# Split projections inside the attention, and split gate and up in the experts, of a hybrid attention and mixture-of-experts layer

## What was changed

*Projections.* The projections of all branches and of the index are cut into 24 chunks of 128 columns (queries and keys, "T", two pieces of 128x512 each) and 5 of values ("V", eight pieces of 128 rows and 192 or 256 columns each). Every piece takes 8 steps of three f32r matmuls. ACT makes the leading part of weights, DVE the remainder, of 34 loads; u is split once at the start. `FILL` says how many steps are done by the end of each index step and each attention unit: PE now does pieces between units, those of a branch under the branch before it. A and D have no projection stage.

*Results.* ACT takes each T piece from PSUM as a leading part, DVE the remainder (`rest_of_piece`); SP writes them to memory ("qk_hi", "qk_lo"), values likewise. For each of 24 heads SP loads them back, stacked: 64 rows of leading part over 64 of remainder for queries, keys twice, so that two f32r matmuls of 128 rows make a score; for A and the index three parts of 32 rows lie over each other and one f32r matmul makes a score. Units now run head by head (all eight tiles of a head), and bias strips are loaded per head.

*DVE.* Scores are kept negated, so the minimum serves as the exponent's bias and the negation falls away. Top-k steps are spread over units by a table (`TOP`). C's groups are combined from transposed statistics, with POOL spreading factors and adding groups.

*Order.* In A and D a unit's transposes come in its own turn and its values a turn later, one more block of delay.

*Gates.* The branch projection is split too; branches are merged in the order C, A, D, B; the drain after each step is gone.

*Experts.* POOL writes modulated rows during the output projection and gathers those, so ACT's copy needs no modulation. ACT makes the leading part of the rows and of the block's gate and up weights (two halves); DVE the remainder of the rows and of the first half, POOL of the second; gate and up take 24 f32r matmuls. The split is made for every block, with new weights or not. x1 is read again at the end.

The diff, cut to its core:

```diff
+    for last, end in ((last_piece_of("B"), 43), (last_piece_of("C0"), 70), (last_piece_of("C1"), 102),
+                      (last_piece_of("C2"), 134), (last_piece_of("A"), 164), (len(PIECES) - 3, 173)):
+        until = 8 * (last + 1)
...
-            for name in ORDER:
-                n = PROJ[name]
-                landed(n)
-                project_T(n, 2 + KCOLS[name], name in WITH_ADA, between=pending, steps={"C0": 4, "A": 3}.get(name, 1))
-                pe.drain().then_inc(w_used, 1)
-                landed(n + 1)
-                project_V(n + 1, name, VCOLS[name], between=pending)
-                for _ in pending:
-                    pass
-                pe.drain().then_inc(w_used, 1)
...
+                    _, whi, wlo = weights(w)
+                    if CHUNKS[c][0] == "T":
+                        cols = slice(m * HALF, (m + 1) * HALF)
+                        hi, lo = uhi_r[:, k, cols], uT_r[:, k, cols]
+                        whi, wlo = whi[:, k * P:(k + 1) * P], wlo[:, k * P:(k + 1) * P]
+                        o = pb[n % 2][:]
+                        mm(o, whi, hi, start=(k == 0), stop=False)
+                        mm(o, whi, lo, start=False, stop=False)
+                        last = mm(o, wlo, hi, start=False, stop=(k == KT - 1))
+                    else:
+                        wd = sum(x[1] for x in CHUNKS[c][2])
+                        hi, lo = uhi_r[:, k, m * P:(m + 1) * P], uT_r[:, k, m * P:(m + 1) * P]
+                        whi, wlo = (x[:, k % 4 * 256:k % 4 * 256 + wd] for x in (whi, wlo))
+                        o = pb[n % 2][:, 0:wd]
+                        mm(o, hi, whi, start=(k == 0), stop=False)
+                        mm(o, hi, wlo, start=False, stop=False)
+                        last = mm(o, lo, whi, start=False, stop=(k == KT - 1))
...
+            def score(g):
+                name, h, j, k0, k1 = UNITS[g]
...
+                    if name == "A" and j % 4 == 0 and m == 0:
+                        pe.wait_ge(aq_in[j // 4], 96 * (h + 1))
+                    o = score_place(a)
+                    for c in range(k0 * P, k1 * P, HALF):
+                        wd = min(HALF, k1 * P - c)
+                        at = o[:, c - k0 * P:c - k0 * P + wd]
+                        if name == "A":
+                            last = mm(at, q_map(m)[:, j * P:(j + 1) * P], k_map(H, m)[:, c:c + wd], start=True, stop=True)
+                        else:
+                            q, (khi, klo) = q_stack(H)[:, j * P:(j + 1) * P], k_stacks(H)
+                            mm(at, q, khi[:, c:c + wd], start=True, stop=False)
...
+            for g in range(len(UNITS)):
+                if g + 2 < len(UNITS) and not A0 - 2 <= g < A0:
+                    score(g + 2)
+                if g >= A0:
+                    transpose_probs(g)
+                    if g > A0:
+                        weigh_values(g - 1)
+                else:
+                    weigh_values(g)
+                if g + 1 < A0:
+                    transpose_probs(g + 1)
+                project(FILL[N_IDX + g])
+                for kind, i in extras(g):
+                    extra(kind, i)
+                if g == A0 - 1:
...
-                for hf in range(2):
-                    for k in range(2):
-                        last = mm(pair[n % 2][hf], wbr[n % 4][:, k, :],
-                                  oT[:, b, k, hf * HALF:(hf + 1) * HALF], start=(k == 0), stop=(k == 1))
+                if n % KT == 0:
+                    pe.wait_ge(o_lo, n // KT + 1)
+                for k in range(2):
+                    whi, wlo = wb_hi[n % 4][:, k, :], wb_lo[n % 4][:, k, :]
+                    for hf in range(2):
+                        o, cols = pair[n % 2][hf], slice(hf * HALF, (hf + 1) * HALF)
+                        hi, lo = SR_r[:, 2 + k, cols], oT_r[:, slot, k, cols]
+                        mm(o, whi, hi, start=(k == 0), stop=False)
+                        mm(o, whi, lo, start=False, stop=False)
+                        last = mm(o, wlo, hi, start=False, stop=(k == 1))
...
             def gate_up(b, r, slot):
-                pe.wait_ge(e_in[r], (b // 2 + 1) * 32 if isinstance(b, int) else b * 16 + (32 - 16 * r))
-                pe.wait_ge(xt_taken, b + 1)
+                pe.wait_ge(lo_ready, b + 1 + LO0)
+                pe.wait_ge(w_split, b + 1 + SPLIT0)
                 if refill(b):
                     pe.wait_ge(ht_taken, b - 1)
                 for k in range(KT):
-                    last = mm(pb[r][:], XT[:, r, k * P:(k + 1) * P], expert_w[:, slot, k * HALF:(k + 1) * HALF],
-                              start=(k == 0), stop=(k == KT - 1))
+                    if k == 4:
+                        pe.wait_ge(w_split_pool, b + 1)
+                    hi, lo = (x[:, r, k * P:(k + 1) * P] for x in (XT_hi, XT_lo))
+                    whi, wlo = (x[r][:, k * HALF:(k + 1) * HALF] for x in (e_hi, e_lo))
+                    mm(pb[r][:], hi, whi, start=(k == 0), stop=False)
+                    mm(pb[r][:], hi, wlo, start=False, stop=False)
+                    last = mm(pb[r][:], lo, whi, start=False, stop=(k == KT - 1))
...
+            def leading_experts(b, r):
+                act.wait_ge(e_in[r], (b // 2 + 1) * 32 if isinstance(b, int) else b * 16 + (32 - 16 * r))
+                if refill(b):
+                    act.wait_ge(gu_ready, b - 1)
+                for half in range(2):
+                    fn(expert_half(e_hi[r], half), raw_half(act, b, half), ACT.Copy).then_inc(w_hi, 1)
...
             def act_block(b, r, least):
                 if least < NB - 1:
                     take_rows(b + 1, 1 - r, least + 1)
+                    leading_experts(b + 1, 1 - r)
...
+            def rest_of_experts(b, r):
+                pool.wait_ge(w_hi, count(b, 2, HI0))
+                nc.gpsimd.tensor_tensor(expert_half(e_lo[r], 1), raw_half(pool, b, 1), expert_half(e_hi[r], 1).bitcast(F32),
+                                        ALU.subtract).then_inc(w_split_pool, 1)
+
+            def pool_block(b, r, least):
+                if least < NB - 1:
+                    gather_rows(b + 1, 1 - r, least + 1)
+                rest_of_experts(b, r)
...
+            def rest_of_piece(n):
+                if is_T(n):
+                    dve.wait_ge(piece_hi, T_DONE[n])
+                    what = CHUNKS[PIECES[n][0]][1]
+                    _, hi, lo = stage(n)
+                    dst, src = in_order(lo, pb[n % 2][:], what)
+                    lead, _ = in_order(hi.bitcast(F32), pb[n % 2][:], what)
+                    v.scalar_tensor_tensor(dst, src, q_scale(what), lead, ALU.mult, ALU.subtract).then_inc(lo_ready, 1)
...
             def dve_block(b, r, least):
+                if least < NB - 1:
+                    rest_of_rows(b + 1, 1 - r)
+                    rest_of_experts(b + 1, 1 - r)
                 dve.wait_ge(gsig_ready, b + 1)
```

More of the change, by code:

```diff
@@ L14 @@
 from contextlib import ExitStack
-from itertools import islice
 import numpy as np
@@ new lines, with pieces_of_block, _top_table @@
+FILL = _fill_table()
+N_BEFORE_IDX = 8 * (N_FIRST + 2)
+def pieces_of_block(b):
+    before = FILL[b - 1] if b else N_BEFORE_IDX
+    return range(before // 8, FILL[b] // 8)
+TOP_STEPS = [(j, r) for j in range(2, NT) for r in range(TOPK // 8)]
+def _top_table():
+    out = [max(0, b - 7) for b in range(N_IDX)]
+    cost = [(j + 1) * P + 150 for j, _ in TOP_STEPS]
+    done, acc = out[-1], 0
+    total = sum(cost[done:])
+    for d in range(A0 - 1):
+        while done < len(TOP_STEPS) and acc + cost[done] <= total * (d + 1) / (A0 - 1) + 1e-6:
+            acc += cost[done]
+            done += 1
+        out.append(done)
+    return out + [len(TOP_STEPS)] * (len(UNITS) + N_IDX - len(out))
@@ L95, in build, with landed_count, q_scale @@
+def landed_count(w):
+    return 16 * sum(len(CHUNKS[LOADS[i][0]][2]) for i in range(w % 3, w + 1, 3))
+MAPS = lambda g: 2 if A0 <= g < D0 else 1
+N_MAPS = 224
+def q_scale(what):
+    return {"Aq": -32 ** -0.5, "Bq": -0.125, "C0q": -0.125, "C1q": -0.125, "C2q": -0.125, "Dq": -0.125}.get(what, 1.0)
 def build(nc, t, out, scratch):
@@ L631, in project_V @@
[L631 to L642 removed]
+            turn = nc.tensor.transpose
@@ L659, in _ @@
+            for n in range(KT):
+                turn_x(n)
+            for n in range(KT, 2 * KT):
+                project(n - KT + 1)
+                turn_x(n)
             pe.wait_ge(const_in, 16 * N_CONST)
             pe.wait_ge(lam_ops, 1)
-            mm(psT[:, HALF:HALF + 2], PT[0:32, 1, 0:P], PT[0:32, 1, P:P + 2], start=True, stop=True).then_inc(lam_sum, 1)
-            tab = tables()
-            project_T(2, 3, between=tab, steps=2)
-            for _ in tab:
-                pass
```

1835 lines of the change are left out of this document (1094 added, 741 removed).

## The program it belongs to

```
mod = silu(c) @ w_ada + b_ada                # shift, scale, gate for both halves
u = x * (1 + scale_a) + shift_a
parts = split(u @ w_in)                      # queries, keys, values of A B C D, index, gates
o_a = differential attention, dense causal, 4 heads of two maps with 32 columns
o_b = attention in a window of 128, 4 heads, with a sink per head
o_c = three dilated windows (1, 4, 16), 4 heads each, joined by their denominators
o_d = attention over the 256 keys of the highest index score per query, 4 heads
merged = sum over i of sigmoid(gate_i) * (o_i @ w_branch[i])
x = layer_norm(alpha * x + (1 + gate_a) * (merged @ w_out))
v = x * (1 + scale_f) + shift_f
y = routed_moe(v)                            # 16 experts, two per token, blocks of 128 rows
   h = silu(rows @ w_exp_gate[e]) * (rows @ w_exp_up[e]);  result = h @ w_exp_down[e]
out = layer_norm(alpha * x + (1 + gate_f) * y)
```

## Where the time went without the edit

| | us |
|---|---|
| median of 3 runs | 2429.76 |
| lowest, highest | 2425.75, 2480.77 |
| span of the profiled execution | 2493.3 |
| PE, DVE, ACT, POOL busy in it | 2219.9, 1053.8, 623.5, 267.7 |
| mean granted clock of PE | 0.860 |

### One profiled run, no edit

The page is one execution under the profiler, slowest core; times in us unless marked ns, Lnnn a source line. Parts: engine busy times, 40 slices in busy tenths (PEclk is TensorE's granted clock), DMA queues, the critical chain, the costliest instruction groups (busy, mean ns, idle before and its releaser), DMA issues. The chain is left out here.

```text
span 2493.3 us, 22069 instructions
## 1 busy us (share of the span) xinstructions
PE 2219.9 (89%) x7363; PEld 1285.3 (52%) x7364; DVE 1053.8 (42%) x2077; ACT 623.5 (25%) x1566; POOL 267.7 (11%) x246
## 2 busy tenths in 40 slices
PE   3999999998999998999997999999999659999970
PEld 2344554654746544565565777677744234444430
DVE  3089728539166276775224112222234431111127
ACT  1132241230330510453244111111101212222323
POOL 0000005005022050000041000000000010000115
PEclk9956859859779597689788999999999869999985
DMA  8240102102112021000101121212012148667524
GB/s 274 62 134 0 51 1 68 51 17 65 37 36 66 17 68 25 5 1 34 34 1 43 45 59 43 60 50 63 21 54 86 43 131 282 229 209 236 192 93 162
DMA packets 173171, 196.09 MB, mean 79 GB/s; under 512 B 21684, under 2 KB 147440, under 8 KB 172528
## 3 DMA queue, kind: packets, MB, share of 16 engines
q1 hardware_dynamic: 157032, 147.01, 19.3%
q0 software_dynamic: 7344, 26.74, 3.2%
q10 hardware_dynamic: 8704, 21.14, 2.2%
HBM read 217.35 MB, written 32.31 MB: 100 GB/s over the span
## 5 line engine op out<-in xcount | busy, mean ns | idle before, releaser
L617 PE MATMUL pb<-uT,ring 128*128 128x512 f32 x832 | 380.8, 613 | 15.0 <-ACT modT L986 10.3
L617 PEld LDWEIGHTS pb<-uT,ring 128*128 128x128 f32 x832 | 159.5, 196 | 210.6 <-issue 192.5
L940 PE MATMUL pb<-oT,qkv 128*128 x496 | 226.6, 611 | 17.0 <-DMA oT<-in_w_exp_up 16.9
L767 PE MATMUL psS<-qkv 64*128 64x256 f32 (+7 forms) x544 | 236.0, 610 | 3.3 <-ACT qkv L986 2.6
L802 PE MATMUL pb<-PT,qkv 128*64 128x128 f32 x976 | 212.0, 366 | 11.1 <-ACT PT L1076 9.7
L845 PE MATMUL psS<-uT_r,ring_r 128*128 128x512 f32 x512 | 200.4, 391 | 0.0
L802 PEld LDWEIGHTS pb<-PT,qkv 128*64 128x64 f32 x976 | 141.8, 181 | 113.2 <-ACT PT L1076 88.9
L1463 DVE CUSTOM_DVE_ANT_0 SR<-psS,strips 128x128 f32<-128x128 f32 (+7 forms) x168 | 85.0, 506 | 242.1 <-PE psS L767 173.9
L986 ACT ACTIVATE qkv<-pb 128x512 f32<-128x512 f32 (+4 forms) x102 | 48.5, 476 | 515.8 <-PE pb L617 362.6
L1335 DVE MAX8 top<-isel 128x8 f32<-128x384 f32 (+5 forms) x192 | 171.5, 893 | 6.3
L1336 DVE MATCH_REPLACE8 isel<-top,isel 128x384 f32<-128x384 f32 (+5 forms) x192 | 168.1, 875 | 0.0
(11 more groups left out here) (244 smaller groups left out, 2773.1 us busy)
## 6 DMA issues: line engine op xcount, KB each, us to landing
oT<-in_w_exp_gate SPq DMA_DIRECT2D x31, 1024.0 KB
oT<-in_w_exp_up SPq DMA_DIRECT2D x31, 1024.0 KB
isel<-in_w_exp_down SPq DMA_DIRECT2D x31, 1024.0 KB
ring<-in_w_in SPq DMA_DIRECT2D x33, 512.0 KB, 3.8
PT<-in_w_ada SPq DMA_DIRECT2D x32, 512.0 KB, 3.9
block_results<-qkv ACTq DMA_DIRECT2D x31, 512.0 KB, 4.0
ring<-in_w_in SPq DMA_DIRECT2D x15, 1024.0 KB, 5.3
shifted<-gtab SPq DMA_DIRECT2D x4, 1856.0 KB, 17.8
```

The costliest lines, as they stand in the source:

```text
L617: last = mm(o[:], ring[n % 2][:, k, c * P:(c + 1) * P], uT[:, k, hf * HALF:(hf + 1) * HALF], start=(k == 0), stop=(k == KT - 1))
L767: last = mm(score_place(name, a)[:, c - k0 * P:c - k0 * P + wd], qT[r:r + K, h // 2, j * P:(j + 1) * P], keys[r:r + K, c:c + wd], start=Tr ...
L940: last = mm(pb[r][:], XT[:, r, k * P:(k + 1) * P], expert_w[:, slot, k * HALF:(k + 1) * HALF], start=(k == 0), stop=(k == KT - 1))
```

## Forecast, written ahead of the run

TensorE was busy nearly throughout, often at a low clock, taking turns with VectorE at being full. Stage terms summed to -402 us, 2493.3 to 2091, scaled by 0.9745 to 2038; range 1940 to 2240, the forecast's own 1985 to 2110.

## On the chip

The edit saved 11.2% of the run time.

The changed kernel takes 2166.03 us (median of 4 executions, 2158.5 to 2169.3) against 2443.31 us before (4 executions, 2425.8 to 2480.8): ratio 0.888, 95% interval 0.881 to 0.895, faster. The forecast was 2038 us in a range of 1940 to 2240. The time lies in the range, but above the forecast's own range of 1985 to 2110.

What follows compares the result with a forecast made beforehand.

Steps and rivals of the forecast that it cites:

- the longer of the two sets the time: Front half: PE's and DVE's work overlap, DVE's 565 us exceeds PE's 480; 582 us with loads, 295 less.
- 17 us for loads: Front half: 5 us added for the first head's loads and 12 us where A begins.
- the second rival: Projections: narrow f32r costs as much as f32, PE's 789 us replaces 582; median 2240, chance 0.09.
- the 30.2 us for two blocks: Experts: time between down products two blocks apart with new weights, from 13.5 + 6.3 + 10.4 us.
- the bound of 470: Experts: upper bound in us, with loads of 16 us each time; the forecast took 434.
- the fourth rival: Heads' loads: the round trip through memory is exposed, about 20 us a head; median 2506, chance 0.05.
- A's estimate: Stage A: 128 us, 25 less than before, with bounds of 115 and 153.
- the step took 28: D 26 us less, and the wait before the gates 2 us less.
- scaled by 0.9745: Whole kernel: 2091 us on the profiled execution's clock turned in proportion into a median of 2038.
- the expert split hides: Rival 1, experts: the split costs no time, experts 362 us; median 1968, chance 0.17.
- the clock stays low: Rival 3, front half, A and D: PE's clock stays at 0.53, PE's 480 us become 905; median 2403, chance 0.04.
- the 10 us that the prediction named: Front half: DVE's 30 weight splits wait perhaps 1 us in a third of cases for GpSimd; outside the sum.

Runs made afterwards that it cites:

- PE relieved: Changed kernel with one of the three f32r products of each projection step left out; 2151.4 us, one execution.
- the second profile: The kernel before, run once more unchanged; 2455.6 us, one execution, with a span of 2453.7 us.
- the early loads: Changed kernel with SP loading the next block's gate and up weights ahead of the down weights, waiting only for the raw weights' split; 2042.9 us.

## Looking back

### Why the prediction was right and where it was wrong

**Front half: right in time, in part by luck.** The step "the longer of the two sets the time" gave 582 us; 587.5 were measured, at a clock of 0.94. DVE has 513.5 us (forecast 525) and is busy 87% (forecast over 85%). But PE has 520, not 480: the two are level, and DVE is not ahead, as the step had it. With PE relieved the stretch took 563.5 us, close to the 565 that the step gave DVE; for the last 24 us the two wait for each other. The sum had 17 us for loads in that place, while PE's waits for loads behind the first score are 1.1 us.

**256 columns: right.** The estimate was 114 ns; at the full clock starts are 120 ns apart:

```profile
316.84 0.28 PE L951 MATMUL pb<-ring_r,uhi_r 128*128 128x256 f32 x1
316.96 0.28 PE L952 MATMUL pb<-ring_r,uhi_r 128*128 128x256 f32 x1
```

That disposes of the second rival.

**Gates: right.** 440.8 / 32 = 13.8 us a step against 13.9.

**Experts: right in sign and mechanism, wrong in size.** The failing term is the 30.2 us for two blocks where new weights are waited for; the two shown took 33.7. The load was a little longer (14.2 us from the end of a down product, not 13.5), the split and the hidden rows nearly as forecast (6.5 against 6.3), but PE's own part was 13.0 instead of 10.4: 1.31 us of issue before the transposes, longer transposes, and gate and up 6.5 us where 5.45 was taken from a row at the full clock. Behind the 10 us of idling the clock was at its lower level until 1672.3:

```profile
1668.00:1672.30 4.30, 3.85 (x14) 3.43 (x15) 0.79 (x1) 1.84 (x2) 3.08 (x3) 0.52 0.33 127
1672.30:1680.00 7.70, 7.70 (x28) 5.01 (x27) 3.58 (x4) 3.17 (x3) 4.10 (x1) 1.00 0.21 68
```

Ten times in the stage two blocks in a row take 33.7 to 37.1 us, 344 us together. That is 42 us more than ten times 30.2, which is the 41 us that are missing, and 475 is above the bound of 470. The emphasis was wrong as well: the prediction argued from ACT's order, but what decides is when SP asks.

**Start: wrong, 11 us.** Two waits of PE are new:

```profile
70.98 0.56 PE L1007 MATMUL psT<-nb 32*128 32x2 f32 x2 [6.36 <-DVE nb L1804]
...
128.52 0.42 SPq L769 DMA_DIRECT2D attn_r<-qk_leading  x1
...
131.06 0.66 PE L1031 MATMUL psS<-attn_r,oT_r 96*128 96x384 f32 x1 [8.16 <-issue]
```

The first is for a small product that stands behind the split of u in DVE's order; the sum had 4 us for that split. For the second, the index heads' round trip through memory, the start had no term. The profile names no releaser of it, but by the kernel PE waits there for loads of which SP issues the last at 128.52. This is the fourth rival in small, once, where nothing stands ahead of it. In the heads after it the loads are hidden: up to 718.5 us PE waited 1.1 us for loads.

**A and D: 10 and 8 us too much expected.** A's estimate went by DVE's work at a share of 0.93; the share was 0.75. PE waits for DVE's combination of C instead (L1950, 26 us), since it stands in DVE's order between two units. In D PE's busy time fell by 22 us, from 117 to 95, but the stage with its wait by 20: the step took 28.

**From the profile to the median: wrong, 53 us.** The sum, 2091 us, was scaled by 0.9745 as if the long execution were longer everywhere. Against the second profile it was longer mostly in C0's attention, whose work the change puts into another stretch; an execution near the median of 2429.76 was not profiled. Unscaled the forecast would have been 2091. That step, 53 us, and the differences of the table, 72 us, make 125 of the 128 us between 2038 and 2166; the other 3 lie between the profiled span and the median. Two ends of ranges were added up wrongly as well: with the bounds given, the forecast's own range ends at 2122, not 2110, and the low end of the whole range is 1930, not 1940.

**The other rivals.** The first (the expert split hides, experts 362) was false of this kernel, and is what the early loads make of it, 352. The third (the clock stays low) was false: 0.94 in the front half. The Trainium skill ("TensorE: Matmul & The Clock Gate", section "Why this matters for your kernels") asks to keep TensorE continuously busy for the full rate. Here C0's attention was 97% busy in either of two executions, at 1.00 in one and at 0.55 in the other, so by these traces being busy does not settle the clock.

**SBUF contention, kept out of the sum.** DVE's splits of weights in the front half:

```profile
L1776 DVE TENSOR_TENSOR ring_r<-ring,ring_r 128x1024 fp32r<-128x1024 f32 x27 | 41.3, 1541 | 1.7 <-ACT ring_r L1312 1.5
```

27 splits of 1541 ns in the mean, where those that overlap nothing of GpSimd's take 1.21 to 1.23 us: 8 us more. The Trainium skill ("SBUF — State Buffer", section "Who interferes with whom") has a DVE instruction with two SBUF inputs contend with a GpSimd instruction that reads SBUF. The trace agrees: the slow ones overlap GpSimd's multiplications or the additions behind them, and the price is near the 10 us that the prediction named.

### What to carry to other kernels

A preparing step between a load and its use (here a split) makes the raw buffer free earlier and the load due earlier. Move the load's place in the queue and its wait to match: here that took the stage from 475 to 352 us. Putting two stages that load different engines into one stretch came near the longer of the two sums here, 587 us where DVE with less of PE's work beside it took 564; when the two are level, cutting one of them gives back only a part. Where one execution of a kernel is longer than the median, find the stage in which it is longer before scaling a sum.

### What was not expected of the hardware

The same program ran C0's attention at a granted clock of 0.55 and of 1.00 in two executions, 82.9 and 49.6 us. With fewer products on PE the front half ran at a lower clock, 0.87 against 0.94, in the one execution there is. GpSimd's subtraction of 128x2048 out of two SBUF operands takes 4.5 to 5.0 us in the changed kernel, less than the 2 x 2.98 us that the prediction had for it, where DVE's takes 2.36 in the mean.
